# Another order of the attention block's work inside the mixer's chunks

### What is the reference?

```python
h = rms_norm(x, norm1[l]); z = h @ w_in[l]
x_pool, q, k, v, u_s, v_s, gates = jnp.split(z, splits, axis=-1)
y_a = pool_mixer(x_pool, w_pool[l], pool_scale[l]) @ w_proj_a[l]      # windows 2, 4, 8, 16
q = apply_rope(rms_norm(q, q_norm[l]), cos, sin)                      # 8 heads of 64, k: 2 heads
k = apply_rope(rms_norm(k, k_norm[l]), cos, sin)
y_b = swa_attention(q, k, v, sinks[l]) @ w_proj_b[l]                  # window 128, blocks of 128
y_c = spatial_gating(u_s, v_s, w_s[l], b_s[l], sgu_v_norm[l]) @ w_proj_c[l]
merged = g[:, :, 0] * y_a + g[:, :, 1] * y_b + g[:, :, 2] * y_c      # g = sigmoid(gates)
x = x + merged @ w_out[l]
h = rms_norm(x, norm2[l])
gate, val = jnp.split(causal_dwconv(h @ w_up[l], conv_w[l], conv_b[l]), 2, axis=-1)
x = x + (jax.nn.silu(gate) * val) @ w_down[l]
```

### What was edited?

The same instructions are issued in another order, in the loop over the tiles' chunks alone. TensorE: `tm` is cut into its first two projections (pool channels, q) and the third (k, v, gating v), and the block outputs of the job that started four chunks ago stand between them; `tr` stands behind the odd chunk's second branch, not behind its first gate; the two `qk` stand on either side of the third branch; `pv` stands ahead of the even chunk's first branch; the last job's `fin` comes after the chunks, and `wp` behind the third `wout`. ScalarE follows: both pairs of exponentials stand behind the third tanh. VectorE: masks stand at the top of the even chunk, `fin` behind them, then the q/k sums; the product of gate 0, `pv`, the v sums and the rotary work follow; `normed` is cut in two, the part for v behind `add2`.

```diff
--- before.py
+++ after.py
@@ -350,7 +350,7 @@
             t.wait_ge(m.a_mn, 10 * n + c + 1)
             t.matmul(ps[:, m.b_n[n], 0:w], lhsT=m.ones[:], rhs=sq[:, c % 4, 0:w], start=(c == 0), stop=(c == 7)).then_inc(m.t_mn, 1)
 
-    def tm(l, o):
+    def tm(l, o, n0, n1):
         J, tau = J0[l] + o, tile_of(l, o)
         if o <= 1:
             h, tb = m.hM[1], 128 * o
@@ -360,9 +360,10 @@
         else:
             h, tb = m.hM[tau % 2], job_cols(l, o)[0]
             t.wait_ge(m.v_mn, 8 * n_mix(l, tau) + 8)
-        m.b_tm[J] = [nextT() for n in range(3)]
-        for n, (c0, c1, out) in enumerate(((1024, 1280, (m.a_tm, 6 * J + 1)), (0, 512, (m.v_tm, 12 * J + 4)),
-                                           (512, 1024, (m.v_tm, 12 * J + 5)))):
+        if n0 == 0:
+            m.b_tm[J] = [nextT() for n in range(3)]
+        for n in range(n0, n1):
+            c0, c1, out = ((1024, 1280, (m.a_tm, 6 * J + 1)), (0, 512, (m.v_tm, 12 * J + 4)), (512, 1024, (m.v_tm, 12 * J + 5)))[n]
             b = m.b_tm[J][n]
             take(b)
             for kc in range(8):
@@ -534,7 +535,7 @@
         norm(n_mix(l, 0), 0, 8, nextT())
         for s in range(njobs0 + 3):
             if s < njobs0:
-                tm(l, s)
+                tm(l, s, 0, 3)
             if 0 <= s - 1 < njobs0:
                 tr(l, s - 1)
             if 1 <= s - 2 < njobs0:
@@ -553,34 +554,39 @@
             nxt = tile_jobs(l, tau + 1) if tau + 1 < NMT else []
             start = {2 * k: o for k, o in enumerate(nxt)}
             for c in range(8):
-                if c in start:
-                    tm(l, start[c])
+                j0, j1, j2, j4 = (start.get(c - k) for k in (0, 1, 2, 4))
+                if j0 is not None:
+                    tm(l, j0, 0, 2)
+                if j4 is not None:
+                    fin(l, j4)
+                if j0 is not None:
+                    tm(l, j0, 2, 3)
                 if c == 1 and nxt:
                     u(l, tau + 1)
                 gate(l, tau, c, 0)
-                if c - 1 in start:
-                    tr(l, start[c - 1])
+                if j2 is not None:
+                    pv(l, j2)
                 branch(l, tau, c, 0)
                 gate(l, tau, c, 1)
-                if c - 2 in start:
-                    pv(l, start[c - 2])
                 branch(l, tau, c, 1)
-                if c - 1 in start:
-                    qk(l, start[c - 1], 0)
+                if j1 is not None:
+                    tr(l, j1)
                 gate(l, tau, c, 2)
-                if c - 1 in start:
-                    qk(l, start[c - 1], 1)
+                if j1 is not None:
+                    qk(l, j1, 0)
                 branch(l, tau, c, 2)
-                if c - 3 in start:
-                    fin(l, start[c - 3])
+                if j1 is not None:
+                    qk(l, j1, 1)
                 if tau + 2 < NMT and c >= 6:
                     norm(n_mix(l, tau + 2), 4 * (c - 6), 4 * (c - 5), nextT() if c == 6 else None)
                 if tau == NMT - 1 and c in (2, 3):
                     norm(n_ffn(l, 0), 4 * (c - 2), 4 * (c - 1), nextT() if c == 2 else None)
             if nxt:
-                wp(l, tau + 1)
+                fin(l, nxt[-1])
             for c in range(8):
                 wout(l, tau, c)
+                if nxt and c == 2:
+                    wp(l, tau + 1)
         for f in range(NFT):
             for j in range(NJ):
                 up(l, f, j)
@@ -620,7 +626,7 @@
 
     def tm(l, o):
         J = J0[l] + o
-        pC, pA, pB = (ps[:, m.b_tm[J][n], :] for n in range(3))
+        pC, pA = (ps[:, m.b_tm[J][n], :] for n in range(2))
         a.wait_ge(m.t_tm, 3 * J + 1)
         if J >= 6:
             a.wait_ge(m.t_fin, 3 * qn(J - 5))
@@ -629,6 +635,10 @@
         if J:
             a.wait_ge(m.v_tm, 12 * J - 12 + 9)
         a.activation(out=m.sqr[:, 0:512], in_=pA, func=AF.Square).then_inc(m.a_tm, 1)
+
+    def tm_kv(l, o):
+        J = J0[l] + o
+        pB = ps[:, m.b_tm[J][2], :]
         a.wait_ge(m.t_tm, 3 * J + 3)
         a.activation(out=m.sqr[:, 512:640], in_=pB[:, 0:128], func=AF.Square).then_inc(m.a_tm, 1)
         if J:
@@ -734,6 +744,7 @@
         for s in range(njobs0 + 3):
             if s < njobs0:
                 tm(l, s)
+                tm_kv(l, s)
             if 0 <= s - 1 < njobs0:
                 tr(l, s - 1)
             if 1 <= s - 1 < njobs0:
@@ -751,21 +762,23 @@
             nxt = tile_jobs(l, tau + 1) if tau + 1 < NMT else []
             start = {2 * k: o for k, o in enumerate(nxt)}
             for c in range(8):
-                if c in start:
-                    tm(l, start[c])
+                j0, j1, j4 = (start.get(c - k) for k in (0, 1, 4))
+                if j0 is not None:
+                    tm(l, j0)
+                if j4 is not None:
+                    fin(l, j4)
+                if j0 is not None:
+                    tm_kv(l, j0)
                 if c == 1 and nxt:
                     u(l, tau + 1)
                 gate(l, tau, c, 0)
-                if c - 1 in start:
-                    tr(l, start[c - 1])
                 gate(l, tau, c, 1)
-                if c - 1 in start:
-                    exp(l, start[c - 1], 0)
+                if j1 is not None:
+                    tr(l, j1)
                 gate(l, tau, c, 2)
-                if c - 1 in start:
-                    exp(l, start[c - 1], 1)
-                if c - 3 in start:
-                    fin(l, start[c - 3])
+                if j1 is not None:
+                    exp(l, j1, 0)
+                    exp(l, j1, 1)
                 if tau + 2 < NMT and c >= 6:
                     squares(n_mix(l, tau + 2), 4 * (c - 6), 4 * (c - 5))
                     if c == 7:
@@ -888,6 +902,10 @@
             v.wait_ge(m.t_tr, J)
         v.tensor_tensor(out=b4(m.qkn[:], 10), in0=b4(m.ro[:], 10), in1=rq[:, 0:10].unsqueeze(2).broadcast_to([128, 10, 64]),
                         op=ALU.mult).then_inc(m.v_tm, 1)
+
+    def normed_v(l, o):
+        J = J0[l] + o
+        rq = m.sm[:, J % 2, 16:30]
         if qn(J - 3):
             v.wait_ge(m.t_fin, 3 * qn(J - 3))
         v.tensor_tensor(out=b4(m.vgb[:, J % 3, :], 4), in0=b4(m.gl[:, 256:512], 4), in1=rq[:, 10:14].unsqueeze(2).broadcast_to([128, 4, 64]),
@@ -1010,6 +1028,7 @@
                 pv(l, s - 2)
             if s < njobs0:
                 normed(l, s)
+                normed_v(l, s)
             if 1 <= s - 1 < njobs0:
                 mask(l, s - 1, 0)
                 mask(l, s - 1, 1)
@@ -1023,31 +1042,34 @@
             nxt = tile_jobs(l, tau + 1) if tau + 1 < NMT else []
             start = {2 * k: o for k, o in enumerate(nxt)}
             for c in range(8):
-                j0, j1, j2, j3 = (start.get(c - k) for k in range(4))
+                j0, j2, j4 = (start.get(c - k) for k in (0, 2, 4))
+                if j2 is not None:
+                    mask(l, j2, 0)
+                    mask(l, j2, 1)
+                if j4 is not None:
+                    fin(l, j4)
                 if j0 is not None:
                     sums_qk(l, j0)
+                gated(l, tau, c, 0)
+                if j2 is not None:
+                    pv(l, j2)
+                if j0 is not None:
                     sums_v(l, j0)
-                gated(l, tau, c, 0)
-                if j0 is not None:
                     scale_qk(l, j0)
                     rope_mul(l, j0)
-                if j2 is not None:
-                    pv(l, j2)
                 gated(l, tau, c, 1)
                 add1(l, tau, c)
                 if j0 is not None:
                     rope_add(l, j0)
                     normed(l, j0)
-                if j1 is not None:
-                    mask(l, j1, 0)
                 gated(l, tau, c, 2)
-                if j1 is not None:
-                    mask(l, j1, 1)
                 add2(l, tau, c)
-                if j3 is not None:
-                    fin(l, j3)
+                if j0 is not None:
+                    normed_v(l, j0)
                 if tau == NMT - 1 and c == 4:
                     norm(n_ffn(l, 0), 0, 8)
+            if nxt:
+                fin(l, nxt[-1])
             if tau + 2 < NMT:
 
                 norm(n_mix(l, tau + 2), 0, 4)
```

### Where does the old version spend its time?

One profiled execution on the slowest core, in us unless ns is written; L12 is line 12 of the kernel. 1 busy time (PEld: TensorE's weight loads), 2 busy tenths in 40 slices (PEclk: granted clock), 3 DMA queues, 4 the chain that ended last, 5 costly groups with the idle time before them and its releaser, 6 DMA issues.

```text
span 2443.5 us, 38280 instructions; the slowest of 8 cores (2423.5 to 2443.5 us)
## 1 busy us (share of the span) xinstructions
PE 2013.8 (82%) x11861; PEld 1096.9 (45%) x11861; DVE 1405.5 (58%) x2665; ACT 1000.9 (41%) x1844; POOL 153.0 (6%) x150
## 2 busy tenths in 40 slices
PE   0357878788889899999985668888788889999999
PEld 0124544444455454544542345444445445555555
DVE  1245455555557675959553455555455485875965
ACT  1244444443434443636331444344443353553633
POOL 2011000010101000000001001000000200000000
PEclk9957899999999999999997679999899999999999
DMA  9700211112229721130485001201015594022021
GB/s 167 143 18 1 70 27 53 43 36 78 43 91 174 142 73 45 45 89 8 104 154 120 10 28 35 78 27 53 27 52 125 93 189 105 18 67 76 9 56 46
DMA packets 95235, 172.16 MB, mean 70 GB/s; under 512 B 11328, under 2 KB 82240, under 8 KB 92736
## 3 DMA queue, kind: packets, MB, share of 16 engines
q0 software_dynamic: 15408, 63.41, 15.6%
q1 hardware_dynamic: 79632, 106.30, 14.8%
HBM read 198.44 MB, written 34.64 MB: 95 GB/s over the span
## 4 chain that ended last, share of the span: by engine, by line
PE 60%; DVE 12%; DMA 9%; issue 8%; ACT 7%; SPq 2%; DVEq 0%; ACTq 0%
PE ps L511 19%; PE ps L523 11%; PE ps L468 9%; PE ps L369 8%; PE ps L498 5%; PE ps L486 3%; DMA xn<-x 3%; SPq L1188 2%; DMA x<-xr 2%; DMA xr<-xw 2%; PE ps L391 2%; PE ps L351 2%; DVE hF L842 1%; ACT L636 1%; DVE th L935 1%
## 5 line engine op out<-in xcount | busy, mean ns | idle before, releaser
L511 PE MATMUL ps<-hF,Wup 128*128 128x438 bf16 (+3 forms) x3520 | 650.6, 343 | 0.1
L967 DVE SCALAR_TENSOR_TENSOR acc<-ps,vecs_s,acc 128x436 f32<-128x436 f32 (+3 forms) x880 | 530.4, 649 | 66.3 <-ACT acc L706 63.3
L706 ACT ACTIVATE acc<-ps,vecs_s 128x436 f32<-128x436 f32 (+3 forms) x440 | 307.0, 702 | 478.8 <-PE ps L511 474.6
L511 PEld LDWEIGHTS ps<-hF,Wup 128*128 128x128 bf16 x3520 | 341.4, 97 | 294.7 <-issue 3.9
L468 PE MATMUL ps<-hM,Wgp 128*128 128x384 bf16 (+2 forms) x2304 | 423.8, 331 | 7.2 <-ACT th L696 7.0
L523 PE MATMUL ps<-gT,Wdn 128*128 128x436 bf16 (+3 forms) x1760 | 328.8, 348 | 39.8 <-DVE xf L985 39.8
L468 PEld LDWEIGHTS ps<-hM,Wgp 128*128 128x128 bf16 x2304 | 227.8, 104 | 164.5 <-issue 44.9
L523 PEld LDWEIGHTS ps<-gT,Wdn 128*128 128x128 bf16 x1760 | 172.9, 99 | 194.1 <-issue 56.0
L696 ACT ACTIVATE th<-ps 128x384 f32<-128x384 f32 (+2 forms) x288 | 131.6, 464 | 294.1 <-PE ps L468 264.2
L935 DVE SCALAR_TENSOR_TENSOR th<-th,ps 128x384 f32<-128x384 f32 (+2 forms) x288 | 149.1, 519 | 175.4 <-PE ps L486 98.9
L369 PE MATMUL ps<-Wtm,hM 128*128 128x512 bf16 (+1 forms) x888 | 193.4, 383 | 8.8 <-DVE qkg L859 8.6
(11 more groups left out here) (121 smaller groups left out, 1668.2 us busy)
## 6 DMA issues: line engine op xcount, KB each, us to landing
Wup<-wup POOLq DMA_DIRECT2D x44, 512.0 KB, 21.1
Wgp<-wgp POOLq DMA_DIRECT2D x16, 1024.0 KB, 26.1
x<-xr SPq DMA_DIRECT2D x80, 192.0 KB, 1.9
Wdn<-wdn POOLq DMA_DIRECT2D x16, 704.0 KB, 71.8
xr<-xw SPq DMA_DIRECT2D x48, 192.0 KB, 4.6
xr<-x SPq DMA_DIRECT2D x48, 192.0 KB, 3.9
xf<-x SPq DMA_DIRECT2D x32, 218.0 KB, 3.2
x<-xf SPq DMA_DIRECT2D x32, 218.0 KB, 2.3
```

The lines of the kernel that those rows point to most:

```text
L511: i = t.matmul(ps[:, b, 0:w], lhsT=m.Wup[j][:, gv, kc, :], rhs=m.hF[:, kc, 0:w], start=(kc == 0), stop=(kc == 7))
L706: a.activation(out=m.acc[:, v % 3, gv, 0:w], in_=ps[:, (2 * v + gv) % 5, 2:2 + w], func=AF.Identity, scale=m.vecs[:, l, 62 + ch * 3 + 2:62 ...
L967: v.scalar_tensor_tensor(out=acc, in0=ps[:, (2 * q + gv) % 5, k:k + w], scalar=m.vecs[:, l, 62 + ch * 3 + k:62 + ch * 3 + k + 1], in1=acc, ...
```

### How long did it take before?

| | |
|---|---|
| time, median of 3 runs | 2436.93 us (2436.06 to 2659.5) |
| the profiled execution | 2444.55 us |
| its span on the slowest core (core 3) | 2443.5 us |
| spans of the eight cores | 2423.5 to 2443.5 us |
| TensorE matmuls (PE) busy | 2013.8 us, 82% |
| VectorE (DVE) busy | 1405.5 us, 58% |
| ScalarE (ACT) busy | 1000.9 us, 41% |
| GpSimd (POOL) busy | 153.0 us, 6% |
| mean granted TensorE clock, core 3 | 0.930 |

### What did the forecast say?

TensorE's order was taken to bound both mixers, its transposes waiting for VectorE's chain. From 2437 us, 40 us saved in the blocks and 10 us lost at tile ends gave 2407; 2405 us was predicted, range 2365 to 2440 us.

### What happened to the run time?

The edit cost 0.78% of the run time.

The changed kernel is slower by 0.8%: the ratio to the kernel before is 1.0078, 95% interval 1.0055 to 1.0101. It took 2456.01 to 2458.71 us, the kernel before 2436 to 2445 us. (The medians on record, 2553.54 against 2439.3 us, mix in executions in which one die ran at a low clock; all times and ratios here leave those out.) 2405 us had been predicted, with 2365 to 2440 us as the range.

A forecast was written before the change was run, and what follows sets the result against it.

The forecast's parts named there:

- The stops themselves: TensorE in the odd chunk: waits of about 2.2 and 1.5 us at the first two branches, then 2 us for exponentials.
- VectorE's chain: VectorE's norm and rotary work ahead of the q/k transposes, 7.8 us without a break; claimed to get hardly shorter.
- a pair of chunks as 23.7 us, 1.7 us less, 30 times: Both mixers' blocks: 25.4 us each before, 23.7 us laid end to end after; 50 us saved in all.
- 10 us of 50 as a deduction: Saving over all blocks taken as 40 us, not 50, since three shorter stops may still pull the clock down.
- "30 times": Both mixers: 30 blocks said to run with the typical 4.06 us transpose wait, each to save 1.7 us.
- The exponentials' stop: TensorE waits 2 us for the exponentials, whose 1.28 us table load comes behind the third gate.
- The end of the tile: Last block outputs behind ScalarE's rsqrt, TensorE's third output stage behind their copy: 1.2 us more in 8 tiles, 10 us against.
- The way to the other side: Clock falls after every new stop, returning the saved 50 us, and tile ends cost 2 us each: 2450 us.

### Why was the prediction wrong?

The prediction was 2405 us, with 2365 to 2440 us as the range; the changed kernel takes 2457 us, 0.8% more than before.

**The main cause.** A block's scores come in two pairs, and the second needs the PSUM banks that the exponentials of the first read. Before, the third gate's matmuls (1.47 us) stood between the pairs and covered most of that time. The change puts the first pair behind the third gate, so that one branch (0.50 us) stands there, and ScalarE has the third tanh, a table load of 1.28 us and the first exponential still to do. TensorE stops for 1.9 us where it was 0.8, in all 30 blocks, and behind this stop the clock falls, so that the next block's first projections take, in the block read, 4.26 us instead of 2.77. With the scores and exponentials put back around the third gate (and the transposes moved ahead of the second branch, as the scores need them), the changed kernel took 2407 us, some 50 us less. Moved alone in the kernel before, the scores and exponentials made it 2.65% slower (1.0247 to 1.0284), 65 us. The rest of the change was worth 34 us (2407 against some 2441 us), and this one move more than eats it. No run moved the scores on TensorE without the exponentials on ScalarE; from the rows, 1.0 us of the longer stop is the lost cover and 0.2 us the tanh.

**The stops themselves: right.** That VectorE's chain hardly gets shorter was right (7.8 us from the product of gate 0 to that of gate 2 before, 8.05 after), and so was that TensorE would wait at the odd chunk's first two branches for PSUM banks (2.2 and 1.5 us forecast, 1.78 and 1.48 measured) and 2 us for the exponentials (1.90). The prediction names no stop inside the block outputs; it grew from 0.32 to 0.93 us, for ScalarE copies only after the squares of the q projection.

**The failing step: a pair of chunks as 23.7 us, 1.7 us less, 30 times.** Durations at full clock were laid end to end, and the chance that the clock falls behind the new stops got 10 us of 50 as a deduction. By the prediction's own counts the stops don't get shorter: 2.2, 1.5 and 2 us come in place of 4.06 and 0.76. So the 1.7 us could hardly be anything but what the low clock had cost, counted as won. It had cost the kernel before 34 us (with matmuls filled into the long stop it took 2404 to 2410 us), but in the changed kernel the clock falls at another place: matmuls filled into the stop at the scores alone gave back 26 us, although they were extra work. The time in which TensorE wasn't idle in both mixers went from 933.7 to 936.2 us, so nothing of this cost was saved. From a tile's second block to its third, transposes to transposes, the kernel takes 25.8 us where it took 26.0.

**"30 times" was wrong as well.** The 4.06 us stop stood in two of a tile's three blocks, so in 20; in the first, the transposes waited 0.7 us and there was nothing to win. There the longer stop at the scores is pure loss: from a tile's first block to its second the kernel takes 23.1 us, 21.8 before.

**The exponentials' stop was seen and priced as harmless.** It stood in the 23.7 us with its 2 us. With the scores around the third gate again, the blocks took 21.4 and 23.6 us instead of 23.1 and 25.8. The prediction never asked what this one part of the change cost beside the others.

**The end of the tile: mis-sized, without consequence.** 10 us against were predicted. In a full tile the block outputs now stand 2.71 us for the copy behind rsqrt, but the output projection no longer waits for the residual (18.1 us before, 0.3 after). With this part put back the kernel was level with the changed one (1.0082 against 1.0078).

**The way to the other side was named, and only half right:** the clock falls after every one of the new stops and takes the saved time back, 2450 us. It falls behind the stop at the scores; the gates behind the stops at the branches run at full speed (1.46 us), and the tile ends cost next to nothing. That 2450 us lies close to the measured time is in part luck. The range ended at 2440 us, below this named time; a case that the rows can price belonged inside the range.

### What carries over to other kernels?

Where a change splits one long stop of TensorE, don't count the low clock behind it as won: price the case that the clock falls behind one of the new stops. Judge each moved instruction by what stands between it and the one that waits for it: two pairs of scores with a gate between them cost a stop of 0.8 us, with only a branch between them 1.9 us. Before multiplying a saving by the number of blocks, look whether each block has the stop; here a third of them hadn't. When a reordering of many parts disappoints, put back one part at a time; here one of them hid a gain of 34 us.

### What did the runs show of the hardware?

Extra matmuls inside stops made two kernels faster: 400 of them, in 20 stops of 4.06 us and more, took 34 us off the kernel before, and 240, in the 30 stops at the scores, took 26 us off the changed one. The Trainium skill (TensorE: Matmul & The Clock Gate, "What's actually happening") says that the throttled state is the default and activity releases it; the traces agree, as the granted clock was 1.00 behind the filled stop at the scores and 0.62 behind the unfilled one.

A stop of 1.9 us alone need not bring the clock down. In the changed kernel the first block of a tile has no wait at its branches, and this one stop stands ahead of the next projections, which run at full speed here (core 3):

```profile
511.20 0.86 PE L392 MATMUL ps<-qT,kT 64*128 64x512 bf16 x2 [1.90 <-ACT ex L670]
512.01 4.49 PE L370 MATMUL ps<-Wtm,hM 128*128 128x256 bf16 x24
```

Leaving out each mixer's first such tile, which has other waits ahead of it, there are 64 such places on the eight cores: in 32 the 24 matmuls take 4.5 us, in the other 32 they take 5.6 to 6.2 us behind the same stop. Behind the second block, with the two stops at the branches ahead of the one at the scores, 16 matmuls take 3.9 to 4.8 us instead of 2.77 in all 80 places. In the kernel before, where the first block's stop at the scores was 0.8 us, almost all of these places ran at full speed. What decides between the two at a lone stop of 1.9 us stays open; it was not tried.
